# Projections c, u, b, q and gc placed between key tiles 3, 4 and 5, and their weights loaded in that order

**Trace summary.** The page is one execution under the profiler, slowest core; times in us unless marked ns, Lnnn a source line. Parts: engine busy times, 40 slices in busy tenths (PEclk is TensorE's granted clock), DMA queues, the critical chain, the costliest instruction groups (busy, mean ns, idle before and its releaser), DMA issues.

```text
span 400.8 us, 5010 instructions; the slowest of 8 cores (394.8 to 400.8 us)
## 1 busy us (share of the span) xinstructions
PE 268.3 (67%) x1956; PEld 139.0 (35%) x1956; DVE 195.1 (49%) x510; ACT 98.8 (25%) x192; POOL 91.9 (23%) x104
## 2 busy tenths in 40 slices
PE   7999999999999899877788623242532333213445
PEld 3878443546333687433344301111210111001211
DVE  1556854251346000514636099999944444443544
ACT  3595824142033723100112311111000000000302
POOL 6350000000000000001551218181864542220000
PEclk9998989898899999995596958555655565566555
DMA  7999585999999999998899999999999999999992
GB/s 232 311 341 340 179 266 166 334 294 301 297 326 340 337 335 343 343 341 280 254 319 342 341 339 333 342 347 339 324 331 344 340 331 347 331 341 341 336 309 111
DMA packets 19231, 124.70 MB, mean 311 GB/s; under 512 B 2532, under 2 KB 2916, under 8 KB 4872
## 3 DMA queue, kind: packets, MB, share of 16 engines
q0 software_dynamic: 9504, 67.11, 49.6%
q1 hardware_dynamic: 8984, 56.22, 42.5%
q10 hardware_dynamic: 720, 1.05, 0.9%
HBM read 124.12 MB, written 0.26 MB: 310 GB/s over the span
## 4 chain that ended last, share of the span: by engine, by line
PE 46%; DMA 27%; DVE 15%; issue 6%; ACT 4%; POOL 1%; POOLq 0%; DVEq 0%; SPq 0%; ACTq 0%
PE bank L1217 12%; DMA uv_first<-in_experts,last_rows 10%; DMA uv_first<-in_experts,expert 10%; DVE junk_d L1146 8%; PE bank L1457 7%; DMA home<-in_weights 6%; PE bank L1238 4%; PE bank L1239 4%; PE bank L1240 4%; PE bank L1233 2%; PE bank L1432 2%; PE bank L1346 1%; PE bank L1331 1%; POOL uv_first L510 1%; PE bank L1533 1%
## 5 line engine op out<-in xcount | busy, mean ns | idle before, releaser
L510 POOL DMA_INDIRECT ring<-in_experts,expert x26 | 29.9, 1152 | 112.2 <-DVE expert L1102 86.7
L1457 PE MATMUL bank<-ring,spread 128*32 128x256 f32 x208 | 24.6, 627 | 44.6 <-DVE spread L1157 44.6
L1217 PE MATMUL bank<-ring,xT_own 128*64 128x512 f32 x192 | 48.1, 649 | 0.0
L1146 DVE CUSTOM_DVE_ANT_0 junk_d<-ring,xd 128x1024 bf16<-128x1024 f32 x26 | 31.8, 1224 | 24.1 <-DMA ring<-in_experts,expert 22.6
L779 ACT ACTIVATE hid<-dots,rs 128x4 f32<-128x4 f32 (+2 forms) x20 | 5.9, 296 | 128.2 <-DVE dots L1146 128.2
L1457 PE MATMUL bank<-home,spread 128*32 128x256 f32 x96 | 11.4, 633 | 28.0 <-DVE spread L1157 28.0
L1457 PEld LDWEIGHTS bank<-ring,spread 128*32 128x32 f32 x208 | 8.7, 166 | 58.1 <-DVE spread L1157 49.9
L591 ACT ACTIVATE k_rot<-bank 32x512 f32<-32x512 f32 x32 | 18.8, 588 | 21.6 <-PE bank L1240 16.2
L1217 PEld LDWEIGHTS bank<-ring,xT_own 128*64 128x64 f32 x192 | 13.6, 145 | 28.2 <-issue 28.2
L1146 DVE CUSTOM_DVE_ANT_0 junk_d<-home,xd 128x1024 bf16<-128x1024 f32 x12 | 14.7, 1225 | 13.9 <-DMA home<-in_experts,expert 13.6
L510 POOL DMA_INDIRECT home<-in_experts,expert x12 | 14.0, 1169 | 32.4 <-PE bank L1457 29.9
(11 more groups left out here) (256 smaller groups left out, 553.1 us busy)
## 6 DMA issues: line engine op xcount, KB each, us to landing
ring<-in_weights SPq DMA_DIRECT2D x40, 1024.0 KB, 13.9
late<-in_weights SPq DMA_DIRECT2D x4, 1024.0 KB, 27.5
home<-in_weights SPq DMA_DIRECT2D x4, 1024.0 KB, 25.8
uv_home<-in_weights SPq DMA_DIRECT2D x2, 1024.0 KB, 17.4
x_sb<-in_x_rest SPq DMA_DIRECT2D x3, 512.0 KB, 8.7
ring<-in_k_first ACTq DMA_DIRECT2D x4, 256.0 KB, 9.4
ring<-in_k_next SPq DMA_DIRECT2D x2, 512.0 KB, 12.8
x_sb<-in_x_first SPq DMA_DIRECT2D x2, 256.0 KB, 3.9
```

The lines of the kernel that those rows point to most:

```text
L510: pool.indirect_dma_start(out=dst, out_offset=None, in_=table, in_offset=bass.IndirectOffsetOnAxis(ap=rows, axis=0)).then_inc(landed, 16)
L1146: v.tensor_tensor_reduce(junk_d[:], uv_slot(s)[:, 0:D], xd[:, set_of(s)], 1.0, 0.0, ALU.mult, ALU.add, accum_out=dots[:, s:s + 1]).then_in ...
L1217: last = pe.matmul(bank[half * OWN:(half + 1) * OWN, b], lhs(2 * part + c), w[:, c, half], start=fresh and part == 0 and c == 0, stop=part ...
L1457: last = pe.matmul(bank[at_quarter(g), b, 0:QW], lhs, w[:, g * QW:(g + 1) * QW], start=start, stop=stop)
```

**Starting point.**

| what | before |
|---|---|
| median of 3 runs | 399.56 us |
| profiled execution, its time / its span | 402.8 / 400.8 us |
| PE, DVE, ACT, POOL busy | 268.3, 195.1, 98.8, 91.9 us |
| DMA moved | 124.70 MB, mean 311 GB/s |
| of it gathers / straight loads (q0 / q1) | 67.11 / 56.22 MB |
| DMA GB/s in the 10 us slices from 40 us | 179, 266, 166, 334 |
| DMA GB/s in the slices from 180 us | 280, 254, 319, 342 |
| chain that ended last | PE 46%, DMA 27%, DVE 15% |

**Task.**

```python
xn = rms_norm(x, g1)
b, c, u, q, k, v, gc, ga = split(xn @ w_in, 8)            # 512x1024 @ 1024x8192
y_conv = (b * causal_dwconv3(c * u)) @ w_out_conv
a = softmax(q1 @ k1.T) - lam * softmax(q2 @ k2.T)         # rotary q and k, causal, 8 heads
y_attn = (rms_norm(a @ v) * (1 - lam_init)) @ w_out_attn
h = x + (sigmoid(gc) * y_conv + sigmoid(ga) * y_attn) @ w_o
# PEER: 8 heads, top 16 x top 16 product keys of 128 -> 16 experts of 16384 for a token and head
experts, gates = top_k_of_product_keys(rms_norm(h) @ w_q)
y = sum(gelu(rms_norm(h) . u[expert]) * gate * v[expert])
out = rms_norm(h + y)
```

**Patch.** The six c, u loads come ahead of k chunk 2, and b, q, gc ahead of k chunk 3. TensorE leaves tile 4 until after b, and tiles 5, 6, 7 until after gc; the splits and turnings of those tiles on ScalarE and VectorE move with them. Between the scores and the values stay ga chunks 2 and 3 and co chunks 0 and 1. Three banks are assigned anew. No work is added or taken away.

```diff
-LOADS = chunks("k", [0, 1, 2]) + [(n, i) for i in range(3) for n in "cu"]
-LOADS += chunks("k", [3]) + [("c", 3), ("u", 3)] + chunks("b") + chunks("q") + chunks("gc") + chunks("ga")
+LOADS = chunks("k", [0, 1]) + [(n, i) for i in range(CHUNKS) for n in "cu"] + chunks("b") + chunks("k", [2])
+LOADS += chunks("q") + chunks("gc") + chunks("k", [3]) + chunks("ga")
 LOADS += chunks("co", [0, 1]) + chunks("v") + chunks("co", [2, 3]) + chunks("ao") + chunks("wo") + chunks("p0") + chunks("p1")
...
-KEY_TILE_BANKS = (0, 1, 2, 3, 5, 1, 2, 3)
...
-HALO_BANK = 0
+HALO_BANK = 5
...
-                if (name, part) == ("k", 2):
+                if (name, part) == ("c", 0):
                     sp.dma_start(rope_sb[0:HD // 2], rope_k).then_inc(rope_in, 16)
...
-            pool.wait_ge(k_ready, KT)
+            pool.wait_ge(k_ready, KT - 1)
             pool.memset(mask_odd[:, 0:T - P], 0.0).then_inc(mask_made, 1)
...
-            split_hi(4)
-            split_hi(5)
             rotate(0)
             rotate(1)
             rotate(2)
...
                 copy(x_hi[:, :, b], x_sb[:, :, b], scale=rs_1[:, b:b + 1]).then_inc(x_hi_done, 1)
-            rotate(4)
-            rotate(5)
-            split_hi(6)
-            split_hi(7)
-
-
             act.wait_ge(w_used, sec_done("u"))
             copy(c_sb[:], bank[:, 4]).then_inc(c_out, 1)
             act.wait_ge(halo_zero, 1)
@@ -671,15 +663,19 @@
                 .then_inc(cuT_out, 1)
             act.wait_ge(lam_mm, 1)
             act.activation(lam_s[:], bank[:, 7, 0:2], ACT.Exp).then_inc(lam_exp, 1)
-            rotate(6)
+            split_hi(4)
             act.wait_ge(w_used, sec_done("b"))
             copy(b_sb[:], bank[:, 6]).then_inc(b_out, 1)
-            rotate(7)
-
-
+            split_hi(5)
+            rotate(4)
+            split_hi(6)
             act.wait_ge(qT_mm, 1)
             act.wait_ge(qT_zero, 1)
             copy(own_queries(0), turned_queries(0)).then_inc(qT_ready, 1)
+            split_hi(7)
+            rotate(5)
+            rotate(6)
+            rotate(7)
...
-            split_lo(4)
-            split_lo(5)
             dve.wait_ge(own_turned, 1)
...
-                dve.wait_ge(k_ready, KT)
+                dve.wait_ge(k_ready, 5)
...
-            rotate(4)
-            rotate(5)
-            split_lo(6)
-            split_lo(7)
-
             dve.wait_ge(w_used, sec_done("u"))
             dve.wait_ge(c_out, 1)
             v.tensor_tensor(cu[:], bank[:, 6], c_sb[:], ALU.mult).then_inc(cu_ready, 1)
...
             convolve()
-            rotate(6)
+            split_lo(4)
             dve.wait_ge(bT_mm, 1)
             v.tensor_tensor(bzT[:].rearrange("p n t -> p (n t)"), c_sb[:], bank[:, 7], ALU.mult)\
                 .then_inc(bz_ready, 1)
-            rotate(7)
+            split_lo(5)
+            rotate(4)
             rotate_queries()
+            split_lo(6)
             dve.wait_ge(qT_mm, 1)
             dve.wait_ge(qT_zero, 1)
             v.tensor_copy(own_queries(1), turned_queries(1)).then_inc(qT_ready, 1)
+            split_lo(7)
+            dve.wait_ge(q_ready, 2)
+            rotate(5)
+            rotate(6)
+            rotate(7)
...
 
                 pe.wait_ge(kw_lo_done, t - 1)
-                if t >= 5:
-
-                    pe.wait_ge(k_ready, {5: 2, 6: 3, 7: 4}[t])
+                if t in (5, 6):
+
+                    pe.wait_ge(k_ready, {5: 2, 6: 1}[t])
                 b = KEY_TILE_BANKS[t]
...
@@ -1347,28 +1343,22 @@
             first_keys()
             keys(2)
             keys(3, row_factors)
-            keys(4)
             pe.wait_ge(own_ready, 3)
             for part in range(CHUNKS):
                 project_part("c", part, 4, own_x)
                 project_part("u", part, 6, own_x)
-                if part == 0:
-                    pe.wait_ge(k_ready, 1)
                 project_halo(part)
-                if part == 1:
-                    keys(5)
-            keys(6)
             pe.wait_ge(cu_ready, 1)
             turn(4, cu)
             pe.wait_ge(halo_ready, 2)
-            pe.wait_ge(k_ready, 5)
             turn(5, cu_halo).then_inc(cuT_mm, 1)
             pe.wait_ge(lam_dot, 1)
             pe.wait_ge(tables_made, ONES_SET)
             pe.wait_ge(rope_ready, 2)
             pe.matmul(bank[:, 7, 0:2], ones, lam_p[:], start=True, stop=True).then_inc(lam_mm, 1)
             project("b", 6, own_x)
-            keys(7)
+            pe.wait_ge(cuT_out, 2)
+            keys(4)
             pe.wait_ge(b_out, 1)
             pe.wait_ge(lam_exp, 1)
             turn(7, b_sb).then_inc(bT_mm, 1)
@@ -1379,31 +1369,29 @@
                 for part in parts:
                     project_part(name, part, b, own_x)
 
-            pe.wait_ge(k_ready, KT)
-            gate_parts("gc", 3, range(0, 2))
+            pe.wait_ge(k_ready, 4)
+            gate_parts("gc", 3, range(CHUNKS))
             pe.wait_ge(q_ready, 2)
             pe.wait_ge(bz_ready, 1)
             turn(7, q_sb).then_inc(qT_mm, 1)
-            gate_parts("gc", 3, range(2, 3))
-            pe.wait_ge(cuT_out, 2)
+            keys(5)
+            keys(6)
+            keys(7)
+            gate_parts("ga", 2, range(0, 2))
             scores(0)
             scores(1)
-            gate_parts("gc", 3, range(3, 4))
-            gate_parts("ga", 2, range(0, 1))
+
+            def mix_conv(part):
+                project_part("co", part, 4, lambda c: bzT[:, c % J * 2 + c // J])
+
+            gate_parts("ga", 2, range(2, 4))
             turn_prob(0)
             scores(2)
-            gate_parts("ga", 2, range(1, 2))
             scores(3)
             turn_prob(1)
-            gate_parts("ga", 2, range(2, 3))
+            pe.wait_ge(max_ready, 5)
+            mix_conv(0)
             turn_prob(2)
-            gate_parts("ga", 2, range(3, 4))
-            pe.wait_ge(max_ready, 5)
-
-            def mix_conv(part):
-                project_part("co", part, 4, lambda c: bzT[:, c % J * 2 + c // J])
-
-            mix_conv(0)
             turn_prob(3)
             mix_conv(1)
 
...
```

More of the change, by code:

```diff
@@ L96 @@
 WIDTHS = [(b + 1) * P for b in range(BLOCKS)]
-KEY_TILE_BANKS = (0, 1, 2, 3, 5, 1, 2, 3)
+KEY_TILE_BANKS = (0, 1, 2, 3, 5, 1, 0, 4)
 X_BANKS = (4, 6)
 OWN_BANK = 4
-HALO_BANK = 0
+HALO_BANK = 5
 X_PARTS = (range(0, 1), range(1, 2), range(2, 4), range(4, 6), range(6, 8))
```

**Estimate beforehand.** TensorE was taken to bound the kernel to about 160 us, the gathers after the routing the end. Waits of 7.7 us less 4.9 us, less about 3 us, left zero; 1.5 us for the clock gave 401.0 us (394.5 to 407.5).

**After the run.** New time over old: 1.0201, so slower.

The changed kernel takes 407.83 us (median of 4 runs, 406.93 to 408.51), the kernel before 399.60 us beside it: 1.0201 times as long (95% interval 1.0186 to 1.0216), 8.2 us slower. The profiled execution of before (402.8 us) lay 3.2 us above its median and that of after (408.14 us) close to its own, so the two traces show only part of it: the slowest cores are 5.3 us apart, the means of the eight spans 5.6 us (397.4 and 403.0). On two of the chips used later some cores, of one die or in pairs, ran at a lower granted clock than the others and ended later; there cores that were not so are compared with each other.

A forecast was written before the change was run, and what follows sets the result against it.

The forecast's parts named there:

- The side: Whole kernel: slower than before, chance 0.50, against 0.35 for faster and 0.15 for within 0.2%.
- 7.9 us of gains from the earlier loads: Two gains: about 4.9 us from p0 in place before the routing, about 3 us from p1 loaded before the gathers.
- What sets the pace, and that loads would not help early: Up to about 160 us TensorE never pauses and sets the pace; filling early DMA gaps gains nothing there.
- New waits of 7.7 us: TensorE waits once covered by other work: halo product turning 3.0 us, key tile 7 0.7 us, softmax 4.0 us.
- 4.9 us saved because the two p0 chunks are there in time: Before the routing: waits for p0 of 1.73 and 2.05 us and a half-speed second product go, about 4.9 us.
- The forecast's way to a faster kernel: Clock stays high from 181 to 201 us with p0 in place, softmax chain shorter: end at 395 us; faster 0.35.
- 3 us back because p1 is loaded before the gathers: At the first gathers: p1 loads, some 1.2 MB sharing the DMA, are done before them, about 3 us back.
- 1.5 us for the clock: TensorE's clock may fall after new pauses, as after the one at 178 us: 1.5 us added.

The follow-up runs named there:

- the softmax filled: The changed kernel with gc chunks 2 and 3 kept until after key tile 7 and all four ga chunks among scores and softmax; 398.26 us, later 407.41 us.

**Why the prediction was wrong.**

It forecast 401.0 us (394.5 to 407.5); measured were 407.8 us. The side was right, the size not, and the time lies just outside the range. The main cause of the loss is that TensorE now stands in waits for VectorE's results (and, behind those, ScalarE's) that projection chunks used to cover: it is idle 6.2 us longer up to the values, and with 2.0 us less of granted clock that makes 8.2 of the 8.4 us by which the values come later. What the forecast set against this, 7.9 us of gains from the earlier loads, came to 2.8 us.

- **What sets the pace, and that loads would not help early.** Right. TensorE had no pause from 35 us up to the values except one of 1.8 us, and the values come later although the DMA gaps from 50 us are filled.
- **New waits of 7.7 us.** Right, and the main cause. The forecast took 3.0 us for the turning of the halo product, 0.7 us for the last turned key tile and 4.0 us for the softmax. The trace after has 2.7 us (1.52 and 1.20), 0.95 us and 3.6 us (1.12, 0.52 and 1.93): 7.2 us. The chain of ScalarE and VectorE ends 15.4 us after the first scores before and 15.2 us after, and the change took three chunks of 1.94 us out of it. With gc chunks 2 and 3 moved behind key tile 7 and all four ga chunks back in the softmax, and the order of loads otherwise that of the change, these three waits were gone: on one chip (the fourth used) that kernel took 4.5 us less than the change, and 3.8 us less on the cores whose clock was not held down. These cores took 390.1 us with it and 390.4 us with the kernel before, so the new order of loads is not what costs the time.
- **4.9 us saved because the two p0 chunks are there in time.** This term failed. Its parts, waits of 1.73 and 2.05 us and 0.86 us for a product at half speed, add up to 4.6 us. Above all they were read from the slowest core of one execution, which was slowest partly because of them: its values came 1.4 us after the mean of the cores, its second gather 3.9 us. The waits for p0 of the eight cores before were 0, 0, 0.7, 3.8, 2.6, 1.8, 3.4 and 3.0 us, 1.9 us on the mean. From the first product of the values to the second gather the cores gained 2.6 us (52.4 to 49.8 us). The forecast's way to a faster kernel, a clock that stays high once p0 is in place, came true only up to 195 us (granted 1.00 on the slowest core after, then 0.66 and 0.50), and did not make up for the waits.
- **3 us back because p1 is loaded before the gathers.** This failed too. From the second gather to the end the kernel took 208.9 us before and 208.7 us after. By the mean rates of the eight cores 1.1 MB fewer are moved from the first gather on, but 0.8 MB of them (1.2 MB moved before, 0.4 MB after) had gone between the first gather and the second, which is issued 3.8 us after the first in both kernels; behind the second gather the DMA moves 67.4 MB before and 67.1 MB after, at 323 and 322 GB/s. The DMA gap at 190 us in the trace after (0 GB/s, where 226 GB/s went before) is what the earlier loads have become: time in which nothing is left to load until the routing gives expert numbers.
- **1.5 us for the clock.** The right order on the first chip. Adding up, over 5 us windows from 35 to 130 us, the share of the clock that was not granted gives 8.7 us before and 10.7 us after. With both kernels run again on a third chip, the same sum grows by 3.4 us on one die and 4.6 us on the other. The reason given, new pauses, is shown only in part: idle matmuls in the pause at the halo turning brought the projection b behind it back from up to 9.6 us to 7.1 us, yet the kernel took 408.08 us, and 408.07 us without them on the same chip, and the sum stayed 2.7 and 2.9 us above that of the kernel before.

The sum: 7.7 + 1.5 - 4.9 - 3.0 was 1.3 us; in its place stand 6.2 us of idle time (the 7.2 us of new waits, less what some cores no longer met of the old wait of 1.8 us) and 2.0 us of clock, less 2.6 and 0.2 us: 5.4 us, against 5.6 us between the mean spans. The remaining 2.6 us of the 8.2 are not in these two traces, since the profiled execution of before was 3.2 us above its median.

Four chips were used. What the change costs differs from one to the other, while the new waits are nearly the same: 8.2 us on the first by the medians, 6.7 and 6.3 us on the two dies of the third, 3.5 us on those cores of the fourth whose clock was not held down. On the second chip, where the clock was granted nearly in full, the change did not run; an estimate from two of its kernels gives 401.9 us (398.26 us with the softmax filled, and 3.6 us of waits) or 402.9 us (407.74 us with idle matmuls in the halo pause, less the 4.8 us by which b ended later than with the softmax filled), some 3 to 4 us above the kernel before. So the softmax variant's ratio there, 0.9981 (0.9961 to 1.0002) of the kernel before, is not to be held against the change's 1.0201 (1.0186 to 1.0216) on the first chip: by this estimate more than half of the 2.2% between them is the chip and not the 3.6 us of waits. Where the clock is not granted in full, on the first and third chip, the new order is granted less of it than the old one; why that is so stays open.

**What to carry to other kernels.**

A chunk of work that needs nothing is a filler, and what matters is behind which latency it stands: before a reordering, list the places where the busy engine hands over to others and comes back (here three: 3.3 us for the halo product, 4.5 us for the last key tile, 15 us for the softmax) and count the fillers left for each. Loads that come earlier gain only what the engine on the path waited for them, so take that wait from all cores, not from the slowest one, on which it is largest. Taking loads out of a later stage gains nothing where they had run in a time that the stage spends waiting for something else, as 0.8 of 1.1 MB did here: look at the stage's length from start to end, and at when the bytes went. And compare two kernels on the same chip, since here the same change cost 3.5 to 8.2 us on different ones.

**What the runs showed of the hardware that was not expected.**

- The granted clock in the same stretch of nearly the same program differs by chip. In windows of 10 us from 80 to 110 us it was 0.81 to 0.97 on every core of the first, and 1.00 on every core of the second, though all eight were at work there too. The Trainium skill, "TensorE: Matmul & The Clock Gate", section "Seeing it yourself", tells of a peak-current limiter that takes a whole die to 13/16 of the clock once three of its cores run dense matmuls, and holds it while the load lasts. The level agrees (0.81); on the fourth chip, though, it was held on one pair of cores of a die and not on the other pair (0.81 on cores 2 and 3, 1.00 on core 0), and the measurement decides.
- Behind a pause of 1.5 and one of 1.2 us, b took 9.35 us instead of 7.09 us on core 1 of the second chip, with a granted clock of 0.67 and 0.65 in the two windows of 5 us from 60 us and 1.00 before and after; on core 0 of the same execution, behind the same pauses, the clock stayed 1.00 and b took 7.09 us. With matmuls in the pause it took 7.09 us on all eight.
- Six idle matmul calls of 64 output rows by 512 columns, all into the lower 64 partitions of one bank, took 5.36 us (0.45 us for each of their 12 records), where a projection that alternates between the two halves takes 3.65 us for 16.
